# Feed-forwards by seven block products instead of eight, on one Trainium2 core

## The chip, the cores and the metric

One NeuronCore of a Trainium2 chip runs the whole program in one launch. The metric is the device time in microseconds. The kernel before takes 1806.42 us, the median of three runs (1806.12 to 1806.85). The engines are TensorE (PE, matmuls from SBUF into PSUM), VectorE (DVE), ScalarE (ACT), GpSimd (POOL) and SyncE (SP), which issues most DMAs. Each runs its own instructions in order and meets the others at semaphores.

## The reference

Two layers over 512 tokens of 1024 features. With `D_FF` = 2816:

```python
def swiglu_ffn(x, w_gate_up, w_down):
    g, u = jnp.split(x @ w_gate_up, 2, axis=-1)
    return (jax.nn.silu(g) * u) @ w_down

x = x + 0.5 * swiglu_ffn(rms_norm(x, ffn1_norm[layer]), ffn1_w_gate_up[layer], ffn1_w_down[layer])
x = x + mixer(rms_norm(x, mix_norm[layer]))
x = x + 0.5 * swiglu_ffn(rms_norm(x, ffn2_norm[layer]), ffn2_w_gate_up[layer], ffn2_w_down[layer])
```

Layer 0 mixes by attention in chunks with sinks and rotary positions, layer 1 by latent attention. A last RMS norm follows. All is float32. So there are four feed-forwards, each with 44 column blocks of 128 for gate and up and a product back over 2816 features.

## The kernel before

Activations lie transposed, features on partitions, all 512 tokens along the free axis: `xT` is the residual, eight tiles of 128 features. To keep float32 accuracy with fast matmuls, every operand is split in two parts of a reduced format, `hi` = rounded value and `lo` = value - `hi`, and three matmuls are summed: w_hi h_hi, w_hi h_lo, w_lo h_hi (L1189 to L1191 in `products`).

Weights come as blocks. A gate or up block is 1024 x 128 (512 KB), and so is an output block of a group of eight hidden tiles; the third group has six tiles. `GROUPS` sets the order in a feed-forward: gate and up blocks of eight hidden tiles in turn, then eight output blocks, and again. Four slots hold blocks: SyncE loads `w_raw` (L387), ScalarE writes `w_hi` (`high`, L570), VectorE writes `w_lo` (`low`, L795), both three blocks ahead (`AHEAD`), and TensorE makes 8 x 3 matmuls of 512 columns. The order of each engine is written out by hand, with hardware loops (`repeat`, L337) over pairs of tiles.

Behind the matmuls of a gate block VectorE multiplies by the tokens' inverse norm `r_x` (L900), ScalarE applies silu (L613), GpSimd multiplies by `r_x` (L498), VectorE multiplies the up block by that (L906), ScalarE writes `y_hi` (L616) and VectorE `y_lo` (L889). Behind an output block VectorE adds half of it to `xT` (L864). ScalarE squares the new residual (L585) and VectorE adds the squares up (L816) for the next norm; TensorE sums them over the partitions (L1203) and GpSimd takes the power (L489).

In the first attention, GpSimd multiplies by the cosines (L509), VectorE scales tables (L975, L976) and copies from PSUM (L985). In the second, GpSimd adds a rotated key (L534) while VectorE refines the inverse norm with operations on four columns (L841, L843), and value blocks are made with matmuls of 256 columns (L1435 to L1437). At the end the last output product is made with tokens on the partitions (L1523 to L1525), and VectorE turns `xT` (`x_turned`, L879) to add it.

## Time and profile before

| | |
|---|---|
| median of three runs | 1806.42 us |
| profiled execution: its span | 1804.4 us |
| TensorE busy | 1791.8 us, 99% |
| VectorE busy | 918.7 us, 51% |
| ScalarE busy | 621.2 us, 34% |
| GpSimd busy | 140.7 us, 8% |
| granted TensorE clock | 1.000 |
| feed-forwards | three of 360 us from one norm to the next (the second 512.8 to 873.2), the first until 383 |
| attentions | 383 to 513 us and 1234 to 1445 us |

Only the span is known of the profiled execution; what lies around it is taken as the 2.0 us by which the median of the runs exceeds it. Busy times of matmuls are those of pipelined instructions whose durations overlap, so throughput is read from the distance between starts. An engine's busy time says nothing of whether anyone waits for it.

### The profile page before, as it was taken

To read this page: it belongs to the slowest core of one execution; us is meant where nothing else is said; L and a number is where in the kernel's file an instruction comes from. 1 tells how busy PE (TensorE), PEld (TensorE's weight loads), DVE (VectorE), ACT (ScalarE), POOL (GpSimd) and SP (SyncE) were. 2 spreads that over 40 slices of the span, in tenths; PEclk is the share of its full clock that TensorE was granted. 3 is DMA by queue.
4 is the path that set the end of the run, shared out by engine and by line. 5 is a ranking of instruction groups with operands and counts; after the bars stand their busy time and mean duration, and the time that the engine had idled before them with its cause. 6 is when DMAs were issued, how large, how long until landed. Compare 5 with 4: busy or idle time off the path is not lost.

```text
span 1804.4 us, 23229 instructions
## 1 busy us (share of the span) xinstructions
PE 1791.8 (99%) x8569; PEld 1469.2 (81%) x8569; DVE 918.7 (51%) x1393; ACT 621.2 (34%) x1054; POOL 140.7 (8%) x119
## 2 busy tenths in 40 slices
PE   9999999999999999999999999999999999999998
PEld 7888888887888888888888888888867788888886
DVE  5543433468654334445543444456897544344375
ACT  5322222347543223223332231233566443122222
POOL 0100100011011001010110010100000011010010
PEclk9999999999999999999999999999999999999999
DMA  5433333233233333333333333334112333333331
GB/s 176 123 95 93 99 99 90 85 108 92 80 109 98 95 94 102 94 88 97 106 94 98 95 99 94 88 95 123 27 40 63 94 94 115 95 95 103 93 94 58
DMA packets 316434, 170.50 MB, mean 94 GB/s; under 512 B 13329, under 2 KB 311502, under 8 KB 316366
## 3 DMA queue, kind: packets, MB, share of 16 engines
q1 hardware_dynamic: 314656, 167.07, 32.0%
q10 hardware_dynamic: 1710, 2.53, 0.5%
q8 instruction: 41, 0.67, 0.2%
q14 instruction: 27, 0.22, 0.0%
HBM read 163.03 MB, written 2.10 MB: 92 GB/s over the span
## 4 chain that ended last, share of the span: by engine, by line
PE 94%; DVE 2%; ACT 1%; issue 1%; DMA 1%; SPq 0%; POOL 0%; ACTq 0%; DVEq 0%; POOLq 0%
PE bank L1189 29%; PE bank L1191 29%; PE bank L1190 29%; PE bank L1449 2%; PE bank L1472 1%; PE bank L1461 1%; DMA w_raw<-ffn_gu 1%; ACT w_hi L570 0%; DMA m_q<-work 0%; PE bank L1360 0%; PE bank L1203 0%; DVE w_lo L795 0%; DVE acc L816 0%; PE bank L1330 0%; DVE xT L864 0%
## 5 line engine op out<-in xcount | busy, mean ns | idle before, releaser
L1189 PE MATMUL bank<-h_hi,w_hi 128*128 128x512 f32 x1520 | 594.2, 391 | 0.2 <-DVE h_lo L823 0.2
L1191 PE MATMUL bank<-h_hi,w_lo 128*128 128x512 f32 x1520 | 591.6, 389 | 0.0
L1190 PE MATMUL bank<-h_lo,w_hi 128*128 128x512 f32 x1520 | 591.5, 389 | 0.0
L795 DVE TENSOR_TENSOR w_lo<-w_raw,w_hi 128x1024 fp32r<-128x1024 f32 (+2 forms) x316 | 391.3, 1239 | 310.9 <-ACT w_hi L570 302.2
L570 ACT ACTIVATE w_hi<-w_raw 128x1024 fp32r<-128x1024 f32 (+2 forms) x316 | 316.8, 1003 | 287.5 <-PE bank L1191 271.1
L1189 PEld LDWEIGHTS bank<-h_hi,w_hi 128*128 128x128 f32 x1520 | 285.4, 188 | 59.8 <-DVE h_lo L823 0.6
L1191 PEld LDWEIGHTS bank<-h_hi,w_lo 128*128 128x128 f32 x1520 | 285.4, 188 | 59.4
L1190 PEld LDWEIGHTS bank<-h_lo,w_hi 128*128 128x128 f32 x1520 | 285.4, 188 | 58.4
L1189 PE MATMUL bank<-y_hi,w_hi 128*128 128x512 f32 x784 | 306.2, 391 | 0.2 <-DVE w_lo L795 0.2
L1191 PE MATMUL bank<-y_hi,w_lo 128*128 128x512 f32 x784 | 305.1, 389 | 0.0
L1190 PE MATMUL bank<-y_lo,w_hi 128*128 128x512 f32 x784 | 305.1, 389 | 0.0
L498 POOL TENSOR_TENSOR work<-work,r_x 128x512 f32<-128x512 f32 x88 | 114.4, 1300 | 1147.2 <-ACT work L613 1147.2
L1189 PEld LDWEIGHTS bank<-y_hi,w_hi 128*128 128x128 f32 x784 | 147.2, 188 | 31.4 <-DVE w_lo L795 0.6
L864 DVE SCALAR_TENSOR_TENSOR xT<-bank,xT 128x512 f32<-128x512 f32 x104 | 71.8, 690 | 198.2 <-PE bank L1191 198.1
L1191 PEld LDWEIGHTS bank<-y_hi,w_lo 128*128 128x128 f32 x784 | 147.2, 188 | 30.5
L1190 PEld LDWEIGHTS bank<-y_lo,w_hi 128*128 128x128 f32 x784 | 147.2, 188 | 30.3
L616 ACT ACTIVATE y_hi<-work 128x512 f32 (+1 forms) x88 | 55.6, 632 | 336.9 <-DVE work L906 336.9
L613 ACT ACTIVATE work<-work 128x512 f32<-128x512 f32 x88 | 55.6, 632 | 328.5 <-DVE work L900 328.5
L900 DVE TENSOR_TENSOR work<-bank,r_x 128x512 f32<-128x512 f32 x88 | 60.8, 691 | 131.6 <-PE bank L1191 131.5
L906 DVE TENSOR_TENSOR work<-bank,work 128x512 f32<-128x512 f32 x88 | 60.8, 691 | 108.8 <-PE bank L1191 108.8
L889 DVE TENSOR_TENSOR y_lo<-work,y_hi 128x512 f32 (+1 forms) x88 | 60.4, 686 | 35.1 <-ACT y_hi L616 35.0
L591 ACT ACTIVATE h_hi<-xT,gT 128x512 fp32r<-128x512 f32 x40 | 29.0, 725 | 84.9 <-DVE xT L864 84.9
(162 smaller groups left out, 1061.9 us busy)
## 6 DMA issues: line engine op xcount, KB each, us to landing
w_raw<-ffn_gu SPq DMA_DIRECT2D x176, 512.0 KB, 3.8
w_raw<-ffn_d SPq DMA_DIRECT2D x70, 512.0 KB, 3.9
w_raw<-ffn_d SPq DMA_DIRECT2D x24, 384.0 KB, 3.3
w_raw<-a_in SPq DMA_DIRECT2D x10, 512.0 KB, 3.9
w_raw<-a_out SPq DMA_DIRECT2D x8, 512.0 KB, 4.4
w_raw<-b_out SPq DMA_DIRECT2D x8, 512.0 KB, 3.7
w_raw<-b_in SPq DMA_DIRECT2D x5, 512.0 KB, 3.8
w_raw<-b_qup SPq DMA_DIRECT2D x16, 144.0 KB, 2.3
```

The costliest lines, as they stand in the source:

```text
L498: g.tensor_tensor(sgr[:, j, :], sg[:, j, :], r_x[:, :], ALU.mult).then_inc(sgr_done, 1)
L570: last = a.activation(w_hi[:, sl, 0:k, 0:m], w_raw[:, sl, 0:k, 0:m], ACT.Copy)
L613: a.activation(sg[:, j, :], gs[:, j, :], ACT.Silu).then_inc(silu_done, 1)
L616: a.activation(y_hi[:, bass.ds(2 * s + j + 2 * d, 1), :], hid[:, j:j + 1, :], ACT.Copy).then_inc(hid_hi, 1)
L795: last = v.tensor_tensor(w_lo[:, sl, 0:k, 0:m], w_raw[:, sl, 0:k, 0:m], w_hi[:, sl, 0:k, 0:m].bitcast(F32), ALU.subtract)
L864: v.scalar_tensor_tensor(xT[:, j, :], b[:, :], factor, xT[:, j, :], ALU.mult, ALU.add).then_inc(evac_done, 1)
L889: v.tensor_tensor(y_lo[:, at, :], hid[:, j:j + 1, :], y_hi[:, at, :].bitcast(F32), ALU.subtract).then_inc(hid_ready, 1)
L900: v.tensor_tensor(gs[:, j, :], b[:, :], r_x[:, :], ALU.mult).then_inc(evac_done, 1)
L906: v.tensor_tensor(hid[:, j, :], b[:, :], sgr[:, j, :], ALU.mult).then_inc(evac_done, 1)
L1189: t.matmul(b[:, :], wh, hi[:, c, :], start=c == 0, stop=False)
L1190: t.matmul(b[:, :], wh, lo[:, c, :], start=False, stop=False)
L1191: last = t.matmul(b[:, :], wl, hi[:, c, :], start=False, stop=c == k - 1)
```

## The change

Each feed-forward is cut into 30 units. A gate unit is one hidden tile: its gate and its up block (two rows of blocks) by two halves of the 1024 inputs, times two halves of the tokens, 256 each. An output unit is two of the eight output blocks of a group of eight hidden tiles, by two halves of these tiles, times the two token halves. Either is a product of 2 x 2 blocks by 2 x 2 blocks, and is made with seven block products (four k-tiles, three matmuls each, 256 columns) in place of eight, by Strassen's scheme in the form with shared sums. It needs four sums of weight blocks (`S_1` to `S_4`, GpSimd, `weight_sum`) and four of token blocks (`T_1` to `T_4`, VectorE, `mix`). Seven weight blocks of 512 columns are split into high and low per unit (`high_fill` on ScalarE, `low_fill` on VectorE: fills FA and FB of 1024 columns, FC, FD, FE of 512) where there were four. The last six hidden tiles (`STD_AT` on) are still made into the output with plain matmuls of 512 columns. Products 4 and 3 of a unit are made after products 1 and 2 of the next (`product_order`), and some products add onto others in the same PSUM bank.

The hardware loops are gone: the program is written out. Raw weights have six buffers (three units of two loads). The buffers of `w_hi` and `w_lo`, the activations and the temporaries are laid out anew, with the attention's tensors over the same memory. Token halves of the gate are handled apart: GpSimd now multiplies by `r_x` before and after silu, on 256 columns (`normed_gate`, `normed_silu`).

```diff
-GROUPS = [(0, 8), (8, 8), (16, F // P - 16)]
-LAST = GROUPS[-1][1]
...
+HN = S // 2
+PAIRED = 4
+TILES = F // P
...
+    return gate(0, 10) + down(0) + gate(10, 18) + down(1) + gate(18, TILES)
...
+FA, FB, FC, FD, FE = range(5)
+D_B21, D_B22, D_B11, T_1, T_3, T_2, T_4 = range(7)
+P_X = {1: D_B11, 2: D_B21, 3: D_B22, 4: T_4, 5: T_1, 6: T_2, 7: T_3}
+P_W = {1: (0, 0), 2: (0, 1), 6: (1, 0), 5: (1, 1), 4: (2, 0), 7: (3, 0), 3: (3, 1)}
+P_FILL = {1: FA, 2: FA, 6: FB, 5: FB, 4: FC, 3: FD, 7: FE}
...
-            def ffn(n, m):
-                for _, tiles in GROUPS:
-                    t = count["tiles"]
-
-                    def body(s, d, t=t):
-                        for j in range(2):
-                            pool.wait_ge(silu_done, t + 2 * s + j + 1 + 2 * d)
-                            g.tensor_tensor(sgr[:, j, :], sg[:, j, :], r_x[:, :], ALU.mult).then_inc(sgr_done, 1)
-                    repeat(pool, tiles // 2, body)
...
+            def weight_sum(f, u, i):
+
+                if u < NU:
+                    dst = quarter(w_sum[:, (S_1, S_2, S_3, S_4)[i], :])
+                    (a11, a12), (a21, a22) = ([quarters(unit_raw(u, m), UNITS[u][0] == "G")[:, e, :, :] for e in range(2)]
+                                              for m in range(2))
+                    (r0, n0), (r1, n1) = UNIT_LOADS[f, u, 0], UNIT_LOADS[f, u, 1]
+                    if i == 0:
+                        pool.wait_ge(raw_in[r1], n1)
+                        if u > 0:
+                            pool.wait_ge(fill_lo, fill_count(f, FB, u - 1))
+                        g.tensor_tensor(dst, a21, a22, ALU.add).then_inc(sum_done, 1)
+                    elif i == 1:
+                        pool.wait_ge(raw_in[r0], n0)
+                        pool.wait_ge(sum_done, sum_count(f, u, 0) + 1)
+                        g.tensor_tensor(dst, quarter(w_sum[:, S_1, :]), a11, ALU.subtract).then_inc(sum_done, 1)
+                    elif i == 2:
+                        if u > 0:
+                            pool.wait_ge(fill_lo, fill_count(f, FE, u - 1))
+                        g.tensor_tensor(dst, a11, a21, ALU.subtract).then_inc(sum_done, 1)
+                    else:
+                        pool.wait_ge(sum_done, sum_count(f, u, 1) + 1)
+                        if u > 0:
+                            pool.wait_ge(fill_lo, fill_count(f, FD, u - 1))
+                        g.tensor_tensor(dst, a12, quarter(w_sum[:, S_2, :]), ALU.subtract).then_inc(sum_done, 1)
+
+            def normed_gate(f, u, half, m):
+
+                buf = g_1 if half else g_0[u % 2]
+                if half:
+                    pool.wait_ge(e_3, NU * f + u + 1)
+                else:
+                    pool.wait_ge(e_2, NU * f + u + 1)
+                pool.wait_ge(misc_free, m + 2)
+                g.tensor_tensor(buf, buf, r_x[:, half * HN:(half + 1) * HN], ALU.mult).then_inc(gr_done, 1)
+
+            def normed_silu(f, u, half):
+
+                buf = g_1 if half else g_0[u % 2]
+                pool.wait_ge(silu_done, half_count(f, u, half))
+                g.tensor_tensor(buf, buf, r_x[:, half * HN:(half + 1) * HN], ALU.mult).then_inc(sgr_done, 1)
+
...
+                for u in range(NU + 1):
+                    if u < NU:
+                        weight_sum(f, u, 3)
+                    weight_sum(f, u + 1, 0)
+                    weight_sum(f, u + 1, 1)
+                    if u == 0:
+                        power(m)
+                    if u == 1:
+                        normed_gate(f, 0, 0, m)
+                    elif 1 < u < NU and UNITS[u][0] == "G":
+                        normed_gate(f, u, 0, m)
+                    weight_sum(f, u + 1, 2)
+                    if u == 1:
+                        normed_silu(f, 0, 0)
+                        normed_gate(f, 1, 0, m)
+                        normed_silu(f, 1, 0)
...
+            def high_fill(f, kind, u):
+
...
+                a.activation(hi, src, ACT.Copy).then_inc(fill_hi, 1)
...
+            def low_fill(f, kind, u):
...
+                v.tensor_tensor(lo, src, hi.bitcast(F32), ALU.subtract).then_inc(fill_lo, 1)
...
+            def mix(i, k, step):
+
+                x, d = x_pair[i], x_sum
+                if step == 0:
+                    if k > 1:
+                        dve.wait_ge(mixed_lo, k - 1)
+                    v.tensor_tensor(d[:, 0:2, :], x[:, 3:0:-2, :], x[:, 2:4, :], ALU.subtract).then_inc(x_sums, 1)
+                elif step == 1:
+                    dve.wait_ge(x_sums, 3 * k - 2)
+                    v.tensor_tensor(d[:, 2, :], x[:, 1, :], d[:, 0, :], ALU.subtract).then_inc(x_sums, 1)
+                else:
+                    dve.wait_ge(x_sums, 3 * k - 1)
+                    v.tensor_tensor(d[:, 3, :], x[:, 0, :], d[:, 2, :], ALU.subtract).then_inc(x_sums, 1)
+
+            def low_direct(dst, i, k, q):
+                dve.wait_ge(direct_hi, k)
+                v.tensor_tensor(dst[:, 0:3, q, 1, :], x_pair[i][:, 0:3, :], dst[:, 0:3, q, 0, :].bitcast(F32),
+                                ALU.subtract).then_inc(direct_lo, 1)
+
+            def low_mixed(dst, k, q):
+                dve.wait_ge(mixed_hi, k)
+                v.tensor_tensor(dst[:, 3:7, q, 1, :], x_sum[:, :, :], dst[:, 3:7, q, 0, :].bitcast(F32),
+                                ALU.subtract).then_inc(mixed_lo, 1)
+
...
+            def x_added(c, half, src):
+
+                at = xT[:, c, half * HN:(half + 1) * HN]
+                return v.scalar_tensor_tensor(at, src, 0.5, at, ALU.mult, ALU.add)
...
+            def first_half(f, u):
+
+                dve.wait_ge(prod_done, product_count(f, 4, u))
+                dve.wait_ge(sgr_done, half_count(f, u, 0))
+                v.tensor_tensor(hid_half(UNITS[u][1], 0), B_BANKS[u % 2][:, 0:HN], g_0[u % 2], ALU.mult
+                                ).then_inc(e_4, 1)
+
+            def gate_late(f, u):
+
+                dve.wait_ge(prod_done, product_count(f, 3, u))
+                dve.wait_ge(e_6, NU * f + u + 1)
+                if u > 0:
+                    dve.wait_ge(late_half, TILES * f + UNITS[u][1])
+                v.tensor_tensor(g_1, C_BANKS[u % 2][:, 0:HN], u_2[u % 2], ALU.add).then_inc(e_3, 1)
+
+            def second_half(f, u):
+
+                dve.wait_ge(sgr_done, half_count(f, u, 1))
+                dve.wait_ge(e_5, NU * f + u + 1)
+                v.tensor_tensor(hid_half(UNITS[u][1], 1), c_22[u % 2], g_1, ALU.mult).then_inc(late_half, 1)
...
+                    if gate:
+                        dve.wait_ge(prod_done, product_count(f, 2, u))
+                        dve.wait_ge(e_1, at + 1)
+                        if at > 1:
+                            dve.wait_ge(e_4, at - 1)
...
+                    low_fill(f, FA, u + 1)
...
+                    q = COMBINED.get(u)
+                    if q is not None:
+                        k = combine_count(f, q, True)
+                        dve.wait_ge(late_half, TILES * f + 2 * q + 2)
+                        mix(q % 2, k, 0)
+                    if u > 0 and UNITS[u - 1][0] == "G":
...
+                    low_fill(f, FC, u)
+                    if q is not None:
+                        mix(q % 2, k, 2)
...
+                        gate_late(f, u - 1)
...
+                    low_fill(f, FD, u)
+                    low_fill(f, FB, u + 1)
...
+                        v.tensor_tensor(c_22[u % 2], c, u_3, ALU.add).then_inc(e_5, 1)
...
+                    if q is not None:
+                        low_mixed(y_mix, k, q % PAIRED)
+                    low_fill(f, FE, u + 1)
...
+            def product(f, q, u, part=(0, PAIRED)):
...
+                if part[0] == 0:
+                    pe.wait_ge(fill_lo, fill_count(f, P_FILL[q], u))
...
+                    wh, wl = product_w(q, c, 0), product_w(q, c, 1)
+                    xh, xl = x[:, P_X[q], c, 0, :], x[:, P_X[q], c, 1, :]
+                    o = b[:, 0:HN]
+                    on = q in (3, 4, 6, 7)
+                    t.matmul(o, wh, xh, start=c == 0 and not on, stop=False, skip_group_check=on)
+                    t.matmul(o, wh, xl, start=False, stop=False, skip_group_check=on)
+                    last = t.matmul(o, wl, xh, start=False, stop=c == PAIRED - 1, skip_group_check=on)
...
+                for u in range(1, NU):
+                    product(f, 1, u)
+                    product(f, 2, u)
+                    product(f, 4, u - 1)
+                    product(f, 6, u)
+                    product(f, 3, u - 1)
+                    product(f, 5, u)
+                    product(f, 7, u)
```

GpSimd's instructions, in the loop of a feed-forward before (L337 are the loop's own rows; `work` holds the temporaries):

```order
L337 UNCONDITIONAL_BRANCH
L337 ISA
L498 TENSOR_TENSOR work<-work,r_x 128x512 [waits silu_done]
L497 REGISTER_ALU
L498 TENSOR_TENSOR work<-work,r_x 128x512 [waits silu_done]
```

And in one gate unit now (`r_all` is raw weights; L736 is the fourth sum, L723, L727 and L731 the first three of the next unit, L746 the product before silu, L752 the one after):

```order
L736 TENSOR_TENSOR work<-r_all,work 128x512 [waits fill_lo,sum_done]
L723 TENSOR_TENSOR work<-r_all 128x512 [waits fill_lo,raw_in1]
L727 TENSOR_TENSOR work<-work,r_all 128x512 [waits sum_done,raw_in0]
L746 TENSOR_TENSOR work<-work,r_x 128x256 [waits misc_free,e_2]
L731 TENSOR_TENSOR work<-r_all 128x512 [waits fill_lo]
L752 TENSOR_TENSOR work<-work,r_x 128x256 [waits silu_done]
L746 TENSOR_TENSOR work<-work,r_x 128x256 [waits misc_free,e_3]
L752 TENSOR_TENSOR work<-work,r_x 128x256 [waits silu_done]
```

One instruction per hidden tile has become eight, six of which wait for VectorE or ScalarE.

VectorE's instructions in the same loop before, for two blocks of weights and one hidden tile:

```order
L795 TENSOR_TENSOR w_lo<-w_raw,w_hi 128x1024 [waits hi_done]
L900 TENSOR_TENSOR work<-bank,r_x 128x512 [waits pe_done]
L795 TENSOR_TENSOR w_lo<-w_raw,w_hi 128x1024 [waits hi_done]
L889 TENSOR_TENSOR y_lo<-work,y_hi 128x512 [waits hid_hi]
L906 TENSOR_TENSOR work<-bank,work 128x512 [waits sgr_done,pe_done]
```

And in a gate unit that also forms a pair's token sums now (L1181 is `low_fill`; L1189 to L1204 are the pair's; L1343, L1352 and L1426 read a bank):

```order
L1358 TENSOR_TENSOR work<-work 128x256 [waits e_5,sgr_done]
L1181 TENSOR_TENSOR w_all<-r_all,w_all 128x1024 [waits fill_hi]
L1189 TENSOR_TENSOR work<-work 128x512 [waits mixed_lo,late_half]
L1343 TENSOR_TENSOR work<-bank,work 128x256 [waits sgr_done,prod_done]
L1192 TENSOR_TENSOR work<-work 128x256 [waits x_sums]
L1181 TENSOR_TENSOR w_all<-r_all,w_all 128x512 [waits fill_hi]
L1195 TENSOR_TENSOR work<-work 128x256 [waits x_sums]
L1352 TENSOR_TENSOR work<-bank,work 128x256 [waits late_half,e_6,prod_done]
L1199 TENSOR_TENSOR y_all<-work,y_all 128x3x256 [waits direct_hi]
L1181 TENSOR_TENSOR w_all<-work,w_all 128x512 [waits fill_hi]
L1181 TENSOR_TENSOR w_all<-work,w_all 128x1024 [waits fill_hi]
L1426 TENSOR_TENSOR work<-bank,work 128x256 [waits late_half,prod_done,e_7]
```

Of these twelve, nine have both inputs in SBUF; the pair's low of 1024 columns, a fill of 512 and the evacuation of product 2 complete the unit.

## Rows read from the trace of the kernel before

**Rows 1.** the page: TensorE's busy time, and the chain's shares
```profile
PE 1791.8 (99%) x8569; PEld 1469.2 (81%) x8569; DVE 918.7 (51%) x1393; ACT 621.2 (34%) x1054; POOL 140.7 (8%) x119
...
PE 94%; DVE 2%; ACT 1%; issue 1%; DMA 1%; SPq 0%; POOL 0%; ACTq 0%; DVEq 0%; POOLq 0%
```
**Rows 2.** a window: PE, PEld, DVE, ACT, POOL busy us, then clock, DMA share
```profile
512.80:873.20 360.40, 360.40 (x1598) 298.62 (x1597) 158.91 (x179) 107.79 (x132) 29.59 (x23) 1.00 0.33 97
```
**Rows 3.** timeline of TensorE in that stage (start, duration in us)
```profile
1000.12 0.39 PE L1190 MATMUL bank<-h_lo,w_hi 128*128 128x512 f32 x1
...
1000.80 0.39 PE L1190 MATMUL bank<-h_lo,w_hi 128*128 128x512 f32 x1
```
**Rows 4.** timeline of TensorE, value blocks, 22 starts apart
```profile
1265.39 0.28 PE L1435 MATMUL bank<-w_hi,lat_hi 128*128 128x256 f32 x1
...
1268.02 0.28 PE L1436 MATMUL bank<-w_hi,lat_lo 128*128 128x256 f32 x1
```
**Rows 5.** groups by line and shape (busy us, mean ns, idle before)
```profile
L795 DVE TENSOR_TENSOR w_lo<-w_raw,w_hi 128x1024 fp32r<-128x1024 f32 x275 | 357.3, 1300 | 277.6 <-ACT w_hi L570 274.3
...
L900 DVE TENSOR_TENSOR work<-bank,r_x 128x512 f32<-128x512 f32 x88 | 60.8, 691 | 131.6 <-PE bank L1191 131.5
...
L1091 DVE TENSOR_REDUCE sm<-bank 128x1 f32<-128x256 f32 x16 | 6.8, 425 | 0.5
...
L570 ACT ACTIVATE w_hi<-w_raw 128x1024 fp32r<-128x1024 f32 x275 | 288.7, 1050 | 286.7 <-PE bank L1191 270.3 <-issue 8.0 <-DVE work L980 7.1
L613 ACT ACTIVATE work<-work 128x512 f32<-128x512 f32 x88 | 55.6, 632 | 328.5 <-DVE work L900 328.5
...
L723 ACT ACTIVATE v_b<-bank,s_kv 128x256 f32<-128x256 f32 x16 | 6.7, 472 | 13.5 <-PE bank L1437 13.5
...
L498 POOL TENSOR_TENSOR work<-work,r_x 128x512 f32<-128x512 f32 x88 | 114.4, 1300 | 1147.2 <-ACT work L613 1147.2
```
**Rows 6.** the page: loads of the gate and up weights
```profile
w_raw<-ffn_gu SPq DMA_DIRECT2D x176, 512.0 KB, 3.8
```
**Rows 7.** timeline of VectorE and GpSimd around 1006 us
```profile
999.83 1.23 DVE L795 TENSOR_TENSOR w_lo<-w_raw,w_hi 128x1024 fp32r<-128x1024 f32 x1 [0.40 <-ACT w_hi L570]
...
1005.61 1.30 POOL L498 TENSOR_TENSOR work<-work,r_x 128x512 f32<-128x512 f32 x1 [53.10 <-ACT work L613]
...
1006.52 1.48 DVE L795 TENSOR_TENSOR w_lo<-w_raw,w_hi 128x1024 fp32r<-128x1024 f32 x1 [1.65 <-ACT w_hi L570]
```
**Rows 8.** timeline of both around 390 us
```profile
389.42 1.22 DVE L795 TENSOR_TENSOR w_lo<-w_raw,w_hi 128x1024 fp32r<-128x1024 f32 x1
...
389.58 2.21 POOL L509 TENSOR_TENSOR work<-work,cst 128x512 f32<-128x512 f32 x1 [4.91 <-DVE cst L976]
394.34 1.28 POOL L514 TENSOR_TENSOR work<-work,m_q 128x512 f32<-128x512 f32 x1 [2.54 <-DVE m_q L962]
```
**Rows 9.** timeline of both around 1248 us
```profile
1247.37 0.16 DVE L841 TENSOR_TENSOR st<-st 128x4 f32<-128x4 f32 x1
...
1247.49 1.28 POOL L534 TENSOR_TENSOR work<-work,xg 32x512 f32<-32x512 f32 x1 [0.49 <-DVE xg L1055]
...
1247.57 1.22 DVE L843 TENSOR_TENSOR st<-st 128x4 f32<-128x4 f32 x1
```
**Rows 10.** timeline of both around 396 us, VectorE reading PSUM
```profile
395.61 1.30 POOL L509 TENSOR_TENSOR work<-work,cst 128x512 f32<-128x512 f32 x1
...
395.81 1.29 DVE L985 COPY work<-bank 128x512 f32<-128x512 f32 x2 [1.62 <-PE bank L1318]
```
**Rows 11.** timeline of the start
```profile
10.34 0.75 DVE L946 SCALAR_TENSOR_TENSOR h_lo<-xT,gT,h_hi 128x512 fp32r<-128x512 f32 x1 [1.73 <-ACT xT L643]
...
24.25 5.47 DVE L816 TENSOR_TENSOR acc<-acc,sq 128x512 f32<-128x512 f32 x7
...
29.77 0.97 PEld L1203 LDWEIGHTS bank<-ones,acc 128*128 128x128 f32 x8 [1.03 <-DVE acc L816]
```
**Rows 12.** busy times in windows: the last 12 us, columns as above
```profile
1793.00:1805.00 12.00, 4.87 (x22) 3.70 (x20) 5.64 (x13) 1.45 (x4) 1.08 (x2) 0.92 0.22 87
```

More of the change, by code:

```diff
@@ L483, in _ @@
             pool.wait_ge(ready0, 4)
-            count = {"tiles": 0}
             def power(m):
@@ L1117, in _ @@
             n += KV_BLOCKS
-            low(n + AHEAD)
+            low(n + AHEAD, end)
             scaled_q(0, n)
@@ L1195, in sums, with down @@
+            def down(f):
+                n = SEG_AT[f]
+                for j in range(3):
+                    products(n + j, y_hi, y_lo, hid_ready, LAST * f, part=(0, LAST - 2))
+                for j in range(3):
+                    products(n + j, y_hi, y_lo, hid_ready, LAST * f, part=(LAST - 2, LAST))
+                pe.wait_ge(e_3, NU * (f + 1))
+                for j in range(3, KD):
+                    products(n + j, y_hi, y_lo)
+                return n + KD
             def sums(m, blocks):
```

1086 lines of the change are left out of this document (709 added, 377 removed).

## The prediction

> **What bounds the kernel now.** I read the page's busy times and its chain of waits first. TensorE is busy 99% of the span and the chain lies on it for 94% [rows 1]; one feed-forward stage, 360.4 us long, has no TensorE gap at all and a granted clock of 1.00, while VectorE works 158.9 us of it and GpSimd 29.6 [rows 2]. So today only TensorE's work counts. Then I read the spacing of matmul starts in the timeline: 0.68 us for three of 512 columns, so 0.227 each [rows 3], and 2.63 us for 22 of 256 columns, so 0.120 each [rows 4]. A feed-forward of 1584 matmuls at 0.227 is 359 us, which is the stage. Last, I looked in the timeline for what the change makes frequent: GpSimd and VectorE working at once.
>
> **The matmuls.** Two gate/up blocks, or two output blocks of a group of eight tiles, were 48 matmuls of 512 columns: 48 x 0.227 = 10.9 us. A unit is now 7 products x 4 x 3 = 84 matmuls of 256 columns: 84 x 0.120 = 10.1 us. The two spacings differ by 0.107 for 256 columns, so 12 to 13 ns of a matmul are fixed and not halved; of the 12.5% fewer columns 7.4% is left, 0.8 us. There are 30 units a feed-forward (22 gates, 8 outputs) and four feed-forwards: 120 x 0.8 = 96 us less, if TensorE never waits. The last six tiles keep 144 matmuls of 512, 32.6 us.
> The Trainium skill (TensorE: Matmul & The Clock Gate, "Back-to-back issue gap") puts an isolated matmul at columns/2.4 ns plus 2.5, that is 109 ns for 256; it warns that streams with weight loads differ, and the rows above decide with 120. By its figure the saving would be 142 us instead of 96.
>
> **Work of the other engines, a unit.** The weights now have seven blocks of 512 columns to split into high and low, not four. VectorE subtracts in pieces of 1024, 1024, 512, 512, 512. A piece of 1024 takes 1.23 us undisturbed (the group's mean of 1.30 holds disturbed ones), one of 512 0.69, one of 256 about 0.42 [rows 5, 7]. Subtractions 4.5, four evacuations of 256 columns 1.7, one product in SBUF 0.4: 6.6 us. Eight gate units a feed-forward also form the token sums of a pair of hidden tiles (512, 256, 256, then lows of 768 and 1024; 0.69+0.42+0.42+0.96+1.23 = 3.7): 10.3 us. An output unit has seven evacuations instead: 7.5. ScalarE (1.05 for 1024, 0.63 for 512, 0.47 for 256 [rows 5]) has 2 x 1.05 + 3 x 0.63 + 5 x 0.47 = 6.3 us, 8.2 with the pair's highs; it stays under 10.1 and I cost it at nothing, its cover being TensorE's unit. GpSimd makes four weight sums of 512 columns at 1.28 to 1.30 [rows 5, 8] = 5.2, and in gate units four products of 256. The trace has no such product; it costs between 0.65 (half) and 1.30, and I take 0.78, near the proportional end because the row of 512 shows little but streaming. Together 8.3 us. DMA stays at two loads of 512 KB a unit, 3.8 us to land [rows 6], with buffers for three units: nothing, unless a buffer is freed over 6 us late.
> By these sums alone every engine fits in 10.1 us. They must not be added apart, though.
>
> **The term that decides.** In the timeline a VectorE subtraction that begins at 1006.52, while GpSimd's product of 1005.61 runs until 1006.91, takes 1.48 instead of 1.23 and ends 1.09 after GpSimd's end [rows 7]. This repeats: the mean of 1.30 over 275 comes from one such meeting in three. The other way round, GpSimd's product that starts at 389.58 inside a subtraction ending at 390.64 takes 2.21, where the undisturbed one takes 1.28: it ends 1.15 after VectorE's end [rows 8]. The clearest: VectorE's product of four columns, 0.16 before, takes 1.22 and ends with GpSimd's operation, 0.02 after it [rows 9]. But copies from PSUM run at full speed beside GpSimd (two in 1.29), and GpSimd at 1.30 [rows 10]. So a VectorE operation with both inputs in SBUF and a GpSimd operation take turns, whole; one with an input in PSUM is free.
> The Trainium skill (GPSIMD Engine Reference, "8. Key points") says that the two share SBUF interfaces and contend when VectorE has two SBUF inputs or runs in a two-port mode. Our rows show the first half, and that it is full exclusion.
> What each holds, then: VectorE 1.09 for 1024, about 0.02 for nothing, so in proportion 0.81, 0.55 and 0.28 for 768, 512 and 256; GpSimd 1.15 for 512 and, for 256, 0.58 to 1.15, taken as 0.65.
> - plain gate unit (14): VectorE 2 x 1.09 + 3 x 0.55 + 0.28 = 4.1; GpSimd 4 x 1.15 + 4 x 0.65 = 7.2; sum 11.3 us
> - gate unit with a token pair (8): 0.55 + 0.28 + 0.28 + 0.81 + 1.09 = 3.0 more; 14.3
> - output unit (8): 3.8 + 4.6 = 8.4, under TensorE's 10.1
> Both gate sums exceed TensorE's 10.1, and the plain one the old 10.9. What is late next is the pieces that a product waits for, and TensorE waits in most gate units.
> The shared resource is not used without gaps. Both queues are in order, and GpSimd's run of three sums holds back whichever low is next; behind that low wait VectorE's evacuations, behind those GpSimd's own products (e_2, e_3), behind these ScalarE's silu. Lower end: no gap, 11.3 and 14.3. Upper end: no overlap of the two engines at all, 6.6 + 8.3 = 14.9, 18.6 and for outputs 7.5 + 5.2 = 12.7. I take 10% of gaps in gates, 12.4 and 15.7, and 10.3 for outputs, since VectorE's PSUM work fits beside GpSimd and both wait often for ScalarE. Near the lower end, because neither engine has work to do that the other always blocks.
> A feed-forward: 14 x 12.4 + 8 x 15.7 + 8 x 10.3 + 32.6 = 414 us against 360.4: +54, four times +215.
>
> **Start and joints.** Today VectorE starts at 10.34 and the row sums begin at 29.77 [rows 11]. Now VectorE has before them eight copies (5.5), four rounds of token sums (14.8), fills of 1024, 1024 and 512 (3.2), seven adds (5.5): 29 us, and 4.6 of GpSimd's turns between: they begin near 44. TensorE has three products of unit 0 by then (4.3 us) instead of 60 matmuls (13.6), but unit 0 is nearly done, so against the rate above it comes to about 18 us more (bounds 10 and 28). Into the second, third and fourth feed-forward the last residual tile goes through evacuation, gain, two sums, lows of 1024, 768 and 1024 and an add, some 7 us on VectorE and ScalarE, against 27 ready matmuls, 3.2 us: about 5 each with the row sums, 15 in all; nothing waits there now. The output stage is unchanged in matmuls; the transposes of the residual that VectorE still owes there lie beside its first 72 matmuls, 16 us.
> Sum: the profiled execution 1804.4 + 215 + 18 + 15 = 2052 of span, and 2 us of launch around it as the median of 1806.4 has over this span: 2054.
>
> **Rivals.**
> A. My case, gaps around 10%: 1975 to 2140, 2054; chance 0.55.
> B. Poor turns: near the upper end. 14 x 14.9 + 8 x 18.6 + 8 x 12.7 + 32.6 = 491, +131 each, 1806 + 522 + 33 = 2360; from 2140. For it: in-order queues, waits in a ring over three engines, the unmeasured 256-column product. Against: four of VectorE's operations a unit are free to overlap. 0.17.
> C. Turns without gaps: 14 x 11.3 + 8 x 14.3 + 8 x 10.1 + 32.6 = 386, +26 each: 1941, down to 1890. Against: both wait for ScalarE and TensorE within each unit. 0.13.
> D. The other side: exclusion doesn't carry over to these operations (other tiles, other spacing), TensorE stays the bound and gives 1806 - 96 + 33 = 1743. It decides if the exclusive time of a unit drops under 10.1, that is if GpSimd blocks only about five sixths of its turns in plain units and 0.4 of them in those with pairs. Against it: every one of the meetings of rows 7 to 9. 0.06.
> E. TensorE's clock drops in its new waits. Stages so far have 1.00; only the last 12 us, with 7 us idle, show a mean of 0.92 [rows 12]. At half clock a 256-column matmul costs as much as one of 512 now, 0.227, a unit 19.0: in the eight pair units alone 8 x (19.0 - 15.7) = 26 a feed-forward, 2054 + 106 = 2160; in all units 30 x 19 + 32.6 = 603, which is 2810. Waits here are one to three us and spread over products, so I hold it to 0.09, most of it at 2160.
> The Trainium skill (TensorE: Matmul & The Clock Gate, "HAM oscillation — how this bites in real kernels") has kernels whose waits between short bursts drop the clock again and again; that is E, and no row here shows a wait of that kind inside a stage.
>
> **Numbers.** The time is A's, 2054. From 1900 to 2270 lies all of A, most of C, half of B and most of E, and 0.19 is outside, D included. A change of 0.2% (3.6 us) is what a measurement of this kernel can tell. Faster is D alone, 0.06; same 0.01; slower 0.93.
>
> **What would show it.** In the new profile: 256-column matmuls spaced 0.120 within a product; TensorE busy about 85% with waits in gate units, released by VectorE's weight lows; output units near 10.2; GpSimd operations of 512 columns with a mean well over 1.30 and VectorE lows of 1024 over 1.23, those from PSUM at 0.42; the span of feed-forwards two and three near 414. I am wrong if GpSimd's mean stays 1.30 with VectorE's at 1.23 (D), if gate units take 15 us or more at full clock (B), or if the granted clock of the gate stretches falls clearly under 1.00 (E).

## The result and the profile after

The changed kernel takes 2024.07 us (2022.85 to 2026.0, four runs) against 1806.38 for the kernel before: ratio 1.120, interval 1.119 to 1.122. The prediction was 2054 us, slower at 0.93. The mechanism is the one forecast; two terms of its sum were wrong in opposite directions.

The page of the new profile, busy times (answers to [rows 1]):
```profile
PE 1796.9 (89%) x12889; PEld 1670.4 (83%) x12889; DVE 1664.0 (82%) x2324; ACT 952.1 (47%) x1784; POOL 1238.7 (61%) x863
```
TensorE waits now. GpSimd went from 140.7 to 1238.7 us and VectorE from 918.7 to 1664.0, far more than the added operations take undisturbed (GpSimd's 480 sums and 352 products, at 1.30 and 0.72 us, would be some 880 us).

Groups by line and shape (mean ns behind the comma; answers to [rows 5]):
```profile
L736 POOL TENSOR_TENSOR work<-r_all,work 128x512 f32<-128x512 f32 x120 | 212.8, 1773 | 71.9 <-DVE w_all L1181 71.9
...
L723 POOL TENSOR_TENSOR work<-r_all 128x512 f32<-128x512 f32 x120 | 185.8, 1548 | 322.7 <-DMA r_all<-ffn_gu 184.5 <-DVE w_all L1181 138.2
...
L746 POOL TENSOR_TENSOR work<-work,r_x 128x256 f32<-128x256 f32 x176 | 230.6, 1310 | 69.1 <-DVE work L1352 66.9 <-DVE work L1373 2.2
...
L1181 DVE TENSOR_TENSOR w_all<-r_all,w_all 128x1024 fp32r<-128x1024 f32 x120 | 225.5, 1879 | 17.3 <-ACT w_all L865 15.6
...
L1181 DVE TENSOR_TENSOR w_all<-work,w_all 128x512 fp32r<-128x512 f32 x240 | 280.9, 1171 | 1.8 <-ACT w_all L865 0.2
...
L1358 DVE TENSOR_TENSOR work<-work 128x256 f32<-128x256 f32 x88 | 80.1, 910 | 9.3 <-POOL work L752 9.2
...
L1343 DVE TENSOR_TENSOR work<-bank,work 128x256 f32<-128x256 f32 x88 | 36.3, 412 | 9.4 <-POOL work L752 6.7 <-PE bank L1769 2.7
```
GpSimd's sums of 512 columns take 1.55 to 1.77 us where 1.30 is undisturbed, its products of 256 take 1.24 to 1.31. VectorE's lows of 1024 take up to 1.88 (1.23 undisturbed), those of 512 up to 1.17 (0.69), its SBUF product of 256 0.91; the like-sized one that reads PSUM (L1343) takes 0.41, undisturbed. That is the split of [rows 7 to 10], on every group.

Timeline of VectorE and GpSimd in a gate unit (start, duration):
```profile
1043.81 1.31 DVE L1204 TENSOR_TENSOR y_all<-work,y_all 128x1024 fp32r<-128x1024 f32 x1
1044.00 2.28 POOL L736 TENSOR_TENSOR work<-r_all,work 128x512 f32<-128x512 f32 x1
...
1045.04 1.79 DVE L1181 TENSOR_TENSOR w_all<-work,w_all 128x512 fp32r<-128x512 f32 x1
...
1046.25 1.75 POOL L723 TENSOR_TENSOR work<-r_all 128x512 f32<-128x512 f32 x1
1046.76 0.41 DVE L1373 TENSOR_TENSOR work<-bank,work 128x256 f32<-128x256 f32 x1
```
GpSimd's sum ends at 1046.28, 1.16 behind the low that ended at 1045.12; VectorE's next low ends at 1046.83, 0.55 behind that, although it "started" at 1045.04. The next sum ends at 1048.00, 1.17 later. The duration of a blocked operation is its wait plus its own time.

Who waited longest, in total, times, longest:
```profile
ACT work L941 <- POOL work L746: 418.0, 166, 6.0
...
PE bank L1767 <- ACT work L965: 95.1, 47, 3.0
PE bank L1767 <- DVE w_all L1181: 37.2, 36, 3.7
...
POOL work L746 <- DVE work L1352: 66.9, 48, 6.0
```
The largest part of TensorE's waiting is ended by ScalarE's copy L965, and less of it by VectorE's lows (L1181). ScalarE itself waits for GpSimd (silu 418 us for its products) and GpSimd for VectorE, so the circle runs through both. The longest waits inside the units, up to 3.1 us, stand ahead of product 7 in the unit after a pair unit:
```profile
642.75 0.35 PE L1767 MATMUL bank<-h_all,w_all 128*128 128x256 f32 x1 [2.94 <-ACT work L965]
```

**Where the 217.7 us are.** I divide the time by two marks in each feed-forward: the first matmul of unit 1 and the last unit's first late product, 29 units later. Before, 30 units of the second feed-forward last from 506.10 to 833.92, 10.93 each:
```profile
506.10 0.39 PE L1189 MATMUL bank<-h_hi,w_hi 128*128 128x512 f32 x1
...
833.92 0.39 PE L1189 MATMUL bank<-y_hi,w_hi 128*128 128x512 f32 x1
```
After, the 29 units last from 594.77 to 939.08, 344.3 us (341.9, 344.1 and 346.9 in the others):
```profile
594.77 0.36 PE L1767 MATMUL bank<-h_all,w_all 128*128 128x256 f32 x1
594.97 0.28 PE L1768 MATMUL bank<-h_all,w_all 128*128 128x256 f32 x1
595.09 0.28 PE L1769 MATMUL bank<-h_all,w_all 128*128 128x256 f32 x1
...
939.08 0.36 PE L1767 MATMUL bank<-h_all,w_all 128*128 128x256 f32 x1 [0.57 <-ACT work L986]
...
976.65 0.39 PE L1724 MATMUL bank<-y_all,w_all 128*128 128x512 f32 x1
987.55 0.55 PE L1767 MATMUL bank<-h_all,w_all 128*128 128x256 f32 x1 [10.52 <-issue]
...
1004.59 0.36 PE L1767 MATMUL bank<-h_all,w_all 128*128 128x256 f32 x1
```
So the units grew from 4 x 29 x 10.93 = 1267 to 1377 us, +110, and what lies outside them from 539 to 646, +107 (all of it from the profiled executions, 2022.85 us for the changed kernel). One joint: 939.08 to 1004.59 is 65.5 us for what took 43.6 before (144 matmuls of the last output product at 0.227 and a unit of 10.93); 10.9 of it is one pause of TensorE. Within a product the spacing is 0.120, as forecast.

All kernels by these two numbers (times in us; "time" is the median; "units" is the sum of the four stretches in the profiled execution, "rest" that execution's own time less them, and it can lie up to 7 us from the median; ratio to the kernel before, 95% interval):

| kernel | time | ratio | units | rest |
|---|---|---|---|---|
| before | 1806.4 | 1 | 1267 | 539 |
| after | 2024.1 | 1.119 to 1.122 | 1377 | 646 |
| lows read PSUM | 1835.5 | 1.014 to 1.017 | 1189 | 650 |
| half sums | 1872.9 | 1.035 to 1.038 | 1227 | 647 |
| sums on VectorE | 1960.2 | 1.082 to 1.086 | 1333 | 634 |
| matmuls in the waits | 2021.9 | 1.117 to 1.121 | 1368 | 655 |
| order at the joint | 2011.6 | 1.111 to 1.115 | 1371 | 642 |
| matmuls at the joints | 2021.0 | 1.117 to 1.120 | 1370 | 651 |
| tiny sums at one joint | 2008.9 | 1.110 to 1.114 | 1373 | 635 |
| three edits together | 1950.1 | 1.078 to 1.082 | 1323 | 622 |

Differences of up to 9 us between the last two columns are not to be read: the changed kernel and "matmuls in the waits" have profiled executions of the same length and divide it as 1377 + 646 and 1368 + 655. Part of it is the mark: where unit 0 runs longer at half clock, unit 1 is shorter. For the joints I therefore also give the time from the last output matmul to the end of unit 1. It is 36.8, 41.0 and 40.2 us at the three joints of the changed kernel, 118.0 together, and 117.4 in "matmuls in the waits".

### The profile page after: what moved, and what is told of

Same layout as the page of the kernel before. It is cut to its first block and busy times, and to the rows that moved or that the text cites. A ratio compares the mean times of both kernels' runs of the same rounds, so it can differ in the third digit from the quotient of the medians.

```text
span 2021.1 us, 34518 instructions
## 1 busy us (share of the span) xinstructions
PE 1796.9 (89%) x12889; PEld 1670.4 (83%) x12889; DVE 1664.0 (82%) x2324; ACT 952.1 (47%) x1784; POOL 1238.7 (61%) x863
## 5 line engine op out<-in xcount | busy, mean ns | idle before, releaser
L1767 PE MATMUL bank<-h_all,w_all 128*128 128x256 f32 x2464 | 734.7, 298 | 171.6 <-ACT work L965 95.1
L1768 PE MATMUL bank<-h_all,w_all 128*128 128x256 f32 x2464 | 722.6, 293 | 0.0
L1769 PE MATMUL bank<-h_all,w_all 128*128 128x256 f32 x2464 | 721.8, 293 | 0.0
L1767 PEld LDWEIGHTS bank<-h_all,w_all 128*128 128x128 f32 x2464 | 499.7, 203 | 192.7 <-issue 141.7
L1768 PEld LDWEIGHTS bank<-h_all,w_all 128*128 128x128 f32 x2464 | 500.2, 203 | 0.0
L1769 PEld LDWEIGHTS bank<-h_all,w_all 128*128 128x128 f32 x2464 | 498.9, 202 | 0.0
L1181 DVE TENSOR_TENSOR w_all<-work,w_all 128x1024 fp32r<-128x1024 f32 x360 | 454.3, 1278 | 31.1 <-ACT w_all L865 29.4
L1181 DVE TENSOR_TENSOR w_all<-r_all,w_all 128x512 fp32r<-128x512 f32 (+1 forms) x240 | 349.9, 1458 | 96.7 <-ACT w_all L865 94.8
L723 POOL TENSOR_TENSOR work<-r_all 128x512 f32<-128x512 f32 x120 | 185.8, 1548 | 322.7 <-DMA r_all<-ffn_gu 184.5
L865 ACT ACTIVATE w_all<-work 128x1024 fp32r<-128x1024 f32 x360 | 269.0, 767 | 144.5 <-PE bank L1769 133.9
L1767 PE MATMUL bank<-y_all,w_all 128*128 128x256 f32 x896 | 258.3, 288 | 22.3 <-DVE w_all L1181 17.8
L746 POOL TENSOR_TENSOR work<-work,r_x 128x256 f32<-128x256 f32 x176 | 230.6, 1310 | 69.1 <-DVE work L1352 66.9
L736 POOL TENSOR_TENSOR work<-r_all,work 128x512 f32<-128x512 f32 x120 | 212.8, 1773 | 71.9 <-DVE w_all L1181 71.9
L1769 PE MATMUL bank<-y_all,w_all 128*128 128x256 f32 x896 | 256.1, 286 | 0.0
L1768 PE MATMUL bank<-y_all,w_all 128*128 128x256 f32 x896 | 256.1, 286 | 0.0
L752 POOL TENSOR_TENSOR work<-work,r_x 128x256 f32<-128x256 f32 x176 | 217.6, 1236 | 55.3 <-ACT work L941 55.3
L727 POOL TENSOR_TENSOR work<-work,r_all 128x512 f32<-128x512 f32 x120 | 188.1, 1568 | 18.1 <-POOL work L723 1.3
L731 POOL TENSOR_TENSOR work<-r_all 128x512 f32<-128x512 f32 x120 | 197.4, 1645 | 0.0
L1767 PEld LDWEIGHTS bank<-y_all,w_all 128*128 128x128 f32 x896 | 173.9, 194 | 27.3 <-DVE w_all L1181 19.6
L1769 PEld LDWEIGHTS bank<-y_all,w_all 128*128 128x128 f32 x896 | 174.5, 195 | 0.0
```

The source lines that it names most:

```text
L723: g.tensor_tensor(dst, a21, a22, ALU.add).then_inc(sum_done, 1)
L727: g.tensor_tensor(dst, quarter(w_sum[:, S_1, :]), a11, ALU.subtract).then_inc(sum_done, 1)
L731: g.tensor_tensor(dst, a11, a21, ALU.subtract).then_inc(sum_done, 1)
L736: g.tensor_tensor(dst, a12, quarter(w_sum[:, S_2, :]), ALU.subtract).then_inc(sum_done, 1)
L746: g.tensor_tensor(buf, buf, r_x[:, half * HN:(half + 1) * HN], ALU.mult).then_inc(gr_done, 1)
L752: g.tensor_tensor(buf, buf, r_x[:, half * HN:(half + 1) * HN], ALU.mult).then_inc(sgr_done, 1)
```

## Experiments

**Lows read PSUM.**
```
-v.tensor_tensor(lo, src, hi.bitcast(F32), ALU.subtract)   # hi in SBUF
+v.tensor_tensor(lo, src, zero, ALU.subtract)              # zero = bank[4], unit 1 on
```


> Edit: the low parts of the weight factors (units 1 and later) are made on VectorE as raw value minus a zeroed PSUM bank instead of raw value minus its high part, so they have one SBUF input in place of two and the same size and place. This leaves the subtraction of the high part out of the result. Theory (VectorE operations with two SBUF inputs and GpSimd's sums shut each other out, and the sum of both bounds a gate unit): the lows no longer count against GpSimd, what is left to exclude is far under a unit's matmul time of about 10.1 us, plain gate units fall from 12.3 to about 10.2 us and pair units from 13.6 to 10.3-10.8, about 45-56 us a feed-forward; some 190-226 us in all, 1800-1835 us; GpSimd's 512-column sums return from 1.55-1.77 us to near 1.30 and its 256-column products from 1.24-1.31 to near 0.75. Rival (GpSimd's own chain of eight operations a unit, or the fixed order of the queues with its hand-overs, bounds the gate units): GpSimd's means come down, and the time stays within 20 us of 2024.

1835.5 us: 189 us gone, all in the units, half a microsecond above the range expected. Window of the 29 units, and groups:
```profile
552.50:850.30 297.80, 295.32 (x2439) 293.93 (x2437) 225.01 (x351) 163.27 (x272) 224.66 (x199) 1.00 0.37 103
```
```profile
L737 POOL TENSOR_TENSOR work<-r_all,work 128x512 f32<-128x512 f32 x120 | 158.0, 1316 | 114.1 <-DVE w_all L1193 105.7 <-DVE w_all L1195 8.4
L747 POOL TENSOR_TENSOR work<-work,r_x 128x256 f32<-128x256 f32 x176 | 152.5, 867 | 70.1 <-DVE work L1366 58.4 <-DVE work L1389 7.8
```
The same for the changed kernel (TensorE, its loads, VectorE, ScalarE, GpSimd busy; clock):
```profile
594.80:939.10 344.30, 311.23 (x2439) 306.65 (x2437) 299.06 (x352) 160.72 (x273) 291.23 (x199) 0.96 0.32 88
```
The operations keep their number and size, TensorE is busy throughout, and its granted clock is back at 1.00. The fourth sum (L736 before, L737 here) goes from 1773 ns to 1316. A unit is 10.27 us: TensorE is the bound. The rival, a chain of GpSimd operations too long for a unit, is out. L747 stays above its undisturbed 0.74 because VectorE's token sums and its product in SBUF still have two SBUF inputs:
```profile
227.43 1.22 DVE L1193 TENSOR_TENSOR w_all<-r_all,bank 128x1024 fp32r<-128x1024 f32 x1 [0.40 <-ACT w_all L866]
228.15 0.75 POOL L747 TENSOR_TENSOR work<-work,r_x 128x256 f32<-128x256 f32 x1
228.56 0.88 DVE L1203 TENSOR_TENSOR work<-work 128x512 f32<-128x512 f32 x1
228.86 1.76 POOL L732 TENSOR_TENSOR work<-r_all 128x512 f32<-128x512 f32 x1
```
Beside the low from PSUM the product takes 0.75; beside the token sum the next GpSimd operation takes 1.76.

**Half sums.**
```
+if u > 0: dst, a11, a12, a21, a22, s_1, s_2 = (z[:, 0:2, :] for z in (...))   # 256 of 512 columns
```


> Edit: from unit 1 on, GpSimd's four weight sums cover 256 of the 512 columns; the other half of each sum is left out, and everything else runs at full size. Theory (the shared work of VectorE and GpSimd, added up, is what a gate unit lasts): each sum holds the two for about 0.60 us instead of 1.15, 2.2 us less in a unit; a plain gate unit goes from 12.3 to TensorE's 10.1-10.2, a pair unit from 13.6 to about 11.4; eight couples of them in a feed-forward give about 4.4 us each and the late units a little, 150 us in all, about 1870 us (1850-1895). Rival (above some load the two engines lose time in hand-overs, whatever the size of an operation): the count of operations is the same, so less than half of that, above 1950 us.

1872.9 us, as the added-up holds give. The four stretches sum to 1227 us, 150 less, the figure expected. The count of operations stayed, so it is the time held that counts.

**Sums on VectorE.**
```
-g.tensor_tensor(dst, a21, a22, ALU.add)   # weight_sum in GpSimd's order, four a unit
+v.tensor_tensor(dst, a21, a22, ALU.add)   # at four places of VectorE's order
```


> Edit: the four weight sums of each unit go from GpSimd to VectorE, at the places in its order where their inputs and buffers are free; nothing is left out. Theory (exclusion bounds a gate unit by the sum of both engines' two-input SBUF work): four sums of 512 columns cost 4 x 0.55 us on VectorE instead of 4 x 1.15 on GpSimd, so that the exclusive sum of a plain gate unit falls to about 8.7 us, and VectorE's own work, 9.4 us in a plain unit, 13.1 in a pair unit and about 10 in an output unit, takes its place: about 347 us of units and 33 at the joints in a feed-forward against 398 + joints now, 1970 us in all (1930-2000). Rival (what bounds is VectorE being late with the low parts, whoever makes the sums): another 2.8 us of VectorE work in each of 108 units makes it slower than 2024, toward 2100 or more.

1960.2 us, inside the expected range: 64 us faster though the busier engine has more to do.
```profile
580.50:912.10 331.60, 306.11 (x2439) 303.52 (x2437) 305.71 (x469) 166.29 (x274) 126.48 (x86) 0.96 0.33 92
```
Busy is 306 of 332 us on VectorE now, 126 on GpSimd; 30 units come to about 343 us (331.6 x 30/29) against the 347 expected. The 12 us saved outside the units (646 to 634) were not expected; they lie at the joints, where from the last output matmul to the end of unit 1 it now takes 34.2, 36.7 and 35.4 us, 11.7 less in all. So GpSimd's weight sums seem to have held back the first units too.

**The two engines by themselves.** Phases of 8 operations each (16 of VectorE's against PSUM and of its copies and scalings beside GpSimd), on constant tiles, in one run:


> A kernel of its own that computes nothing of the reference: VectorE, GpSimd and ScalarE run short rows of like operations on constant tiles, alone and side by side. Theory (an operation of VectorE with two SBUF inputs and one of GpSimd do not run at once): eight 1024-column subtractions on VectorE beside eight 512-column ones on GpSimd last about 8 x (1.09 + 1.15) = 18 us together instead of 10.4; with 256 columns each about 8 x (0.28 + 0.60) = 7 us instead of 6; beside VectorE's subtraction from PSUM GpSimd's stays at 1.30 us. Open, with no row so far: VectorE with one SBUF input, GpSimd with one or none, and ScalarE beside GpSimd; if what counts is two SBUF inputs on VectorE, all of them run as if alone, and if any SBUF work of VectorE counts, its copy of 1024 columns slows GpSimd as well. Rival (each waits only for the other's reads at a shared port, by bytes): the total lies between, near 14 us.

Windows; columns are VectorE, ScalarE and GpSimd busy (count), the rest of no use here:
```profile
8.10:18.00 9.90, 0.00 (x0) 0.00 (x0) 9.80 (x8) 1.00 0.00 0
18.00:27.20 9.20, 9.17 (x8) 0.00 (x0) 0.00 (x0) 1.00 0.00 0
27.20:45.00 17.80, 16.63 (x8) 0.00 (x0) 17.71 (x8) 1.00 0.00 0
...
50.50:57.60 7.10, 6.46 (x8) 0.00 (x0) 7.02 (x9) 1.00 0.00 0
57.60:67.50 9.90, 9.66 (x16) 0.00 (x0) 9.82 (x9) 1.00 0.00 1
67.50:81.00 13.50, 13.43 (x9) 0.00 (x0) 13.42 (x9) 1.00 0.00 1
...
126.80:134.80 8.00, 0.00 (x0) 0.00 (x0) 7.93 (x9) 1.00 0.00 0
134.80:150.80 16.00, 15.05 (x8) 0.00 (x0) 15.92 (x8) 1.00 0.00 0
...
174.50:183.70 9.20, 9.16 (x8) 0.00 (x0) 7.21 (x9) 1.00 0.00 0
185.00:193.00 8.00, 0.00 (x0) 7.76 (x9) 8.00 (x8) 1.00 0.00 0
```
In order: GpSimd's 512-column subtraction alone, 9.8 us for eight. VectorE's 1024-column one alone, 9.2. Both, 17.8: a strict alternation at 2.20 us a couple, where 18 was forecast. With 256 columns each the eight couples took 7.0 us, as expected. Then VectorE with one input in PSUM (9.7 for sixteen of 512) beside GpSimd (9.8): no loss. VectorE's copy of 1024 columns, one SBUF input, 0.60 us from start to start once GpSimd is done: eight of GpSimd's need 13.4, so they alternate too; so do its scalings. GpSimd's copy of 1024 alone 7.9, beside VectorE's subtraction 15.9: it alternates. GpSimd's memset beside the same (9.2 and 7.2): no loss. ScalarE's copies beside GpSimd: no loss. The rival of sharing by bytes, 14 us, is out.
The Trainium skill (SBUF — State Buffer, "Who interferes with whom") describes one port pair that VectorE shares with GpSimd, held for a whole instruction by a VectorE instruction in a two-port mode (a copy can be one) or by one with two SBUF inputs, the latter only against a GpSimd instruction that reads SBUF. All our phases agree: copy, memset, PSUM and ScalarE.

**Matmuls in the waits.**
```
+if u in COMBINED:
+    for _ in range(8): t.matmul(bank[4][:, 0:P], ones, ones, start=True, stop=True)   # ahead of product 4
```


> Edit: in the pair units TensorE runs eight matmuls of 128 columns on constants into a bank that nothing else uses, before product 4, where it waited about 3.2 us; nothing is left out of the result. Theory (TensorE waits for VectorE and GpSimd, and what its clock does behind a wait costs nothing because it is not what ends last): granted clock of the gate stretches near 1.00 instead of the 0.95 of the whole span, and the time within 4 us of 2024. Rival (the stretches of 3-7 us at clock 0.5 behind each 3.2-us wait lengthen the units): 10 to 40 us faster.

2021.9 us: 2 us less. But the edit missed the waits it was meant for. In the changed kernel no pair unit waits ahead of product 4; the waits of up to 3.1 us stand ahead of product 7 in the next unit (the row at 642.75 above), and there they still are, up to 3.1 us. The eight matmuls (two records each) took 1.7 us of TensorE where it had been working:
```profile
623.74 1.95 PE L1791 MATMUL bank<-ones 128*128 128x128 f32 x16
```
The clock rose in the second feed-forward's units to 0.98 (0.96 without), not to the 1.00 expected:
```profile
594.80:939.10 344.30, 319.34 (x2578) 315.64 (x2579) 304.84 (x354) 162.00 (x275) 290.27 (x198) 0.98 0.32 88
```
So 32 x 1.7 = 54 us more work on TensorE, at a somewhat higher clock, cost nothing: TensorE has room in these units. What half clock behind the long waits costs is not measured by this run alone, since a gain by the clock and a cost of the added matmuls could offset each other. The shared resource bounds it: added up from the trace of the changed kernel, GpSimd's operations and VectorE's with both inputs in SBUF cover 334 of the 344 us of these units, so at most some 10 us a feed-forward are left for all other causes, the clock among them.

**Order at the joint.**
```
 for j in range(KD):
     low(n + j + AHEAD, end)
+    b = product(n + j); v.scalar_tensor_tensor(xT..., b, factor, xT...)   # was below the next two
     if j == KD - 1: low_fill(f, FA, 0)
     if j >= 3 and j % 2: low_mixed(h_mix, ...)
```


> Edit: in the last residual block ahead of a feed-forward VectorE first adds the block's product to the residual stream and only then makes the low part of the first weight factor and that of the last token sums but one; nothing is left out. Theory (part of the 11-us pause at a joint is VectorE's in-order queue: the last evacuation stood 11 us behind its matmul, behind two operations that waited for ScalarE): about 6 us less at each of three joints, 18 us in all, about 2006 us. Rival (GpSimd's and VectorE's shared work, or the chain of token sums behind the evacuation, sets the end of the joint): within 4 us of 2024.

2011.6 us: 12.5 of the 18 expected, between theory and rival. To the end of unit 1 the joints take 34.7, 38.5 and 37.5 us, 7.3 less in all; where the rest of the gain lies the profiles do not show. VectorE's rows at this joint in the changed kernel:
```profile
986.23 1.22 DVE L1181 TENSOR_TENSOR w_all<-r_all,w_all 128x1024 fp32r<-128x1024 f32 x1 [2.07 <-ACT w_all L865]
987.37 1.22 DVE L1204 TENSOR_TENSOR h_all<-work,h_all 128x1024 fp32r<-128x1024 f32 x1
988.51 0.68 DVE L1287 SCALAR_TENSOR_TENSOR xT<-bank,xT 128x512 f32<-128x512 f32 x1
```
The last evacuation (988.51) stood 11.9 us behind the last matmul of its block (976.65), behind a low that waited for ScalarE. Moved up, it ran at 980.09, yet the first product began at 983.56 with a pause of 9.2 instead of 10.9:
```profile
983.56 0.55 PE L1767 MATMUL bank<-h_all,w_all 128*128 128x256 f32 x1 [8.80 <-issue]
```
It began 0.11 us behind the low part of the first weight factor, which VectorE made from 982.23 to 983.45 after waiting 1.47 for ScalarE. So the queue's order was one part of the pause (1.7 us of it at each joint, 2.1 at the last), and the wait for ScalarE ahead of that low is another.

**Tiny sums at one joint.**
```
-v.tensor_tensor(d[:, 2, :], x[:, 1, :], d[:, 0, :], ALU.subtract)
+v.tensor_tensor(d[:, 2, 0:w], x[:, 1, 0:w], d[:, 0, 0:w], ALU.subtract)   # w = 2 at the joint into the third
```


> Edit: at the joint between the second and the third feed-forward alone, the token sums, their high parts and their low parts are made for 2 of 256 token columns; the rest of them is left out. Theory (a joint is slow because VectorE makes four sets of token sums and splits, about 2.8 us of it each, in turns with ScalarE, while it should add the output blocks to the residual stream): this joint, 22 us longer than before, loses 6 to 12 us, the pause of TensorE falls from 10.9 to under 5 us, and the time is 2012-2018 us. Rival (the last residual block, its gain and square, and the first weight factors, which are all still there, set the joint): under 3 us.

2008.9 us, 15 less, more than the 12 expected. At the joint itself it is 9.9 less to the end of unit 1 (31.1 against 41.0), and 12.4 to the first matmul of unit 1:
```profile
974.46 0.39 PE L1726 MATMUL bank<-y_all,w_all 128*128 128x512 f32 x1
979.73 0.55 PE L1769 MATMUL bank<-h_all,w_all 128*128 128x256 f32 x1 [4.88 <-issue]
...
992.19 0.36 PE L1769 MATMUL bank<-h_all,w_all 128*128 128x256 f32 x1
```
The pause fell from 10.9 to 5.3 us (under 5 was expected) and the first unit from 17.0 to 12.5. About half of this joint's 22 us is the token sums, their highs and lows.

**Matmuls at the joints.**
```
+for _ in range(28 if f == 1 else 44): t.matmul(bank[7][:, 0:P], ones, ones, start=True, stop=True)
```


> Edit: at the three joints into feed-forwards two, three and four TensorE runs 28, 44 and 44 matmuls of 128 columns on constants, into a bank that is free there, in the pause between the last output block and the first product; nothing is left out of the result. After the pause of 10.9 us the first unit ran for some 10 us at clock 0.5 and took 17 us. Theory (TensorE at half clock is on the path of the first unit): with the clock at 1.0 the first unit loses 4 to 6 us at each joint, 12 to 18 us in all, 2006-2012 us. Rival (VectorE, GpSimd and ScalarE set the first unit's time, by the token sums and first weight factors): within 4 us of 2024, the pause in front of unit 1 growing as unit 0 shrinks.

2021.0 us, within 4 of 2024, and none of the 3 us is at the joints: to the end of unit 1 they take 118.9 us together, against 118.0. The rows of the same joint:
```profile
989.58 0.35 PE L1767 MATMUL bank<-h_all,w_all 128*128 128x256 f32 x1 [0.69 <-issue]
989.77 0.28 PE L1768 MATMUL bank<-h_all,w_all 128*128 128x256 f32 x1
989.89 0.28 PE L1769 MATMUL bank<-h_all,w_all 128*128 128x256 f32 x1
...
993.89 0.45 PE L1767 MATMUL bank<-h_all,w_all 128*128 128x256 f32 x1 [1.93 <-DVE w_all L1181]
...
999.96 0.38 PE L1767 MATMUL bank<-h_all,w_all 128*128 128x256 f32 x1 [2.22 <-DVE h_all L1204]
```
The first products now ran at a spacing of 0.12, and then TensorE waited for VectorE's lows: 1.93 and 2.22 us. What the clock gave back there, the wait for VectorE took. Behind the first of these waits the spacing was 0.21 again, and from 985 to 1010 us the granted clock was no higher than without the matmuls (0.75 against 0.79). So full clock throughout unit 0 was not reached, and its worth there is not measured.

**Three edits together.** Sums on VectorE, the order at the joint, and matmuls at the joints.


> Edit: three edits together: weight sums on VectorE, the last residual block added ahead of the low parts that wait for ScalarE, and constant matmuls in TensorE's pause at the joints; nothing is left out of the result. Theory (they act in different places, and their gains add): 1960 less about 12 less what the constant matmuls bring, 1935-1950 us, still above the 1806 of the kernel before. Rival (VectorE is the bound in the first unit too once it makes the weight sums): 1955-1965 us.

1950.1 us, the upper end of what was expected: 10 less than the sums on VectorE alone, a little short of the sum of the single gains (64 + 12.5 + 3). At the joints they add: to the end of unit 1 it is 98.8 us for the three, 19.2 less, against 11.7 and 7.3 by the first two edits alone. It computes what the reference does and is the fastest such version of the seven products that I ran, still 8% over the kernel before.

## Why the prediction held, step by step

- **TensorE alone, 96 us less.** Right in mechanism. With the exclusion taken away the 116 units measured sum to 1189 against 1267: 78 us, or 0.68 a unit where 0.8 was predicted.
- **Exclusion.** Right, and now shown in three ways: lows from PSUM -189 us, half sums -151 (both leave work out of the result, as their texts say), and the alternation of 2.20 us against the forecast 1.09 + 1.15. The guess for a 256-column GpSimd operation was 0.78 and is 0.72 alone; its hold, taken as 0.65, is about 0.59 (7.0 us for eight couples is 0.87 each, less 0.28).
- **Unit times: the mis-sized term.** By the starts of the fourth sum (L736) plain gate units last 12.3 us (12.4 predicted), output units 10.0 on average (10.3), pair units 13.6 (15.7). The 10% of gaps was wrong. With the smaller hold a pair and a plain unit exclude for 25.2 together and take 26.0 (13.7 and 12.3 where they alternate): 3% of gaps. In the 70 us from 1040 to 1110, added up from the trace, GpSimd's operations and VectorE's with both inputs in SBUF cover 69.1, so the shared resource is almost full. A pair unit lasts less than its own exclusive sum (13.6 against 14.1) and a plain one more (12.3 against 11.1), so the pair unit hands work on, and the plain units only look as predicted. Units of the four feed-forwards: about +110 measured, +215 predicted.
- **Start and joints: the other mis-sized term.** 18 + 15 = 33 predicted, 107 measured: each joint 22 to 24 (5 predicted), the start some 31, the end some 9, by the same two marks. The first row sums of TensorE begin at 49.63 instead of 29.77 [rows 11], against my 44, and products 6 and 7 of unit 0 behind them at a spacing of 0.21, half clock; no run tested the start. The joint's working counted only the last tile's chain against 27 ready matmuls. It left out that each of the earlier tile pairs costs VectorE token sums and splits in turns with ScalarE, so that VectorE lags already when the last output block ends. By the runs the token sums with their splits are about 10 of the 22 to 24 us at the joint into the third feed-forward, GpSimd's weight sums 4.3 (sums on VectorE) and the place of the last addition 2.5 (order at the joint), if they add; some 5 to 7 us stay open.
- The two errors, -105 and +74, cancel in good part. That the time came so close is luck: the 30 us of distance from 2054 to 2024 say nothing of how good the terms were.
- **Clock (E).** I wrote that a granted clock clearly under 1.00 in gate stretches would make me wrong. It is 0.96 there, and "waits here are one to three us" left out that the longest, 3.1, come behind five of the eight pair units. But with the exclusion relieved the clock is 1.00 by itself (lows from PSUM), and with it in place the shared work leaves at most some 10 us a feed-forward to the clock. The run with matmuls in the units does not measure it apart. That criterion was too strict: a clock matters only where TensorE ends last.
- **Signs.** TensorE at 89% (85 said), spacing 0.120, GpSimd's 512 columns at 1.55 to 1.77, lows of 1024 over 1.23, PSUM evacuations 0.41 to 0.42: as said. Not as said: the largest part of TensorE's waiting is ended by ScalarE's copy ahead of product 7 (95.1 us), and less by VectorE's lows (37.2). The prediction names ScalarE's silu in the circle, but not that this copy stands behind it in ScalarE's order and holds a product back. Between the powers of two norms the second feed-forward lasts 409.7 us and the third 392.8, against 414; the second contains a joint with token sums, so its nearness to 414 is the same cancelling.
